# Sparse attention mixer: other projection order, compression moved into the attention's first iterations

## The chip, the cores and the metric

One core of a Trainium2 chip runs the whole program. The metric is the device time of one execution in microseconds, as a median over runs. The engines are TensorE (PE, its weight loads PEld), VectorE (DVE), ScalarE (ACT), GpSimd (POOL) and SyncE (SP), which here only issues DMAs.

## The reference, cut to what matters

Two blocks run one after the other on 512 tokens of width 1024; all is fp32. The second block has two layers. The second layer's mixer is the sparse one (`nsa_mixer`), and the change lies in it:

```python
q, kc, vc, ks, vs, kw, vw, gates = split(x @ w_in)      # 16 heads of 64; 4 groups of keys and values
k_cmp = partial_rope(compress(kc, w_ck1, w_ck2, pe), cmp_end)    # 31 compressed keys per group
v_cmp = compress(vc, w_cv1, w_cv2, pe)
# compress: blocks of 32 tokens at stride 16, flattened to 2048, silu(blocks @ w1) @ w2, hidden width 256
o_cmp = softmax(q k_cmp, masked) v_cmp
o_slc = causal attention over the selected blocks       # 8 blocks exist, up to 16 are taken: all of them
o_win = causal attention over a window of 512           # all tokens
o = g0 * o_cmp + g1 * o_slc + g2 * o_win
return o @ w_out
```

## The kernel before

**Weights.** All weights pass as slabs of 1 MB through a ring of 5 slots, in the order of `weight_order`. `Weights.send` (L181) issues them on SP's queue. A slab that needs a used slot waits for the semaphore that frees it, and everything behind it in SP's queue waits too. In the projections a slab is split into a high part (`S.hi`, ScalarE, L201) and a low part (`S.lo`, VectorE, L205), and each product is three matmuls. The slab is free once its low part is made.

**Projections** (`nsa_project`). 16 tiles of 128 features by 512 tokens, 24 matmuls each: 8 query tiles ("rope", from slabs `n_nq`), 4 tiles of compressed keys and values ("flat"), 4 tiles of the other keys ("rope"). A rope tile is copied by ScalarE, rotated by a matmul with `swap` (L2789) and combined by VectorE. A flat tile gets its offsets from VectorE (`kc_out`). Then come the gates (`g_done`) and the token-major values (L2804). SP's program is `W.send(sp)`, then 32 copies that lay the tokens of the flat tiles pairwise into `kpair` (L2893), then 8 copies of the keys into the other 64 partitions (L2900); the stage ends when all have landed.

**Compression** (`nsa_compress`). A stage of its own. ScalarE issues its constants. TensorE makes the hidden layer in four parts (L2937, 64 records in all, as every fp32 matmul leaves two), transposes it (L2948), makes the compressed keys (L2959), rotates them (L2963) and makes the compressed values (L2967). ScalarE applies Silu and copies; VectorE replicates the values' hidden layer (`h1v`, L3004) and rotates the keys.

**Attention** (`nsa_attention`). Semaphores are recycled, with a barrier, ahead of it. It is one software pipeline over 64 units (8 head pairs, 2 kinds of keys, 4 query blocks in the order 3, 2, 1, 0, so 512, 384, 256 and 128 keys wide). TensorE's iteration `it` does the scores of unit `it` (L3086, causal mask added by L3089), the transposes of unit `it - 3` (L3099) and the value product of unit `it - 4` (L3118). VectorE takes the maximum (L3204) and scales (L3216), ScalarE takes the exponential (L3166) and copies the transposes. The scores of unit `it` need the exponentials of unit `it - 2`. The compressed attention runs beside the first units: half a query block of compressed scores in each of iterations 0 to 7 (8 matmuls, 16 records, L3131), its softmax on VectorE and ScalarE, and its transposes in iterations 8 to 11 (L3142). Its product is added at the first head pair's end, in iteration 12 (L3107). The buffers `p` and `pT` lie in `xT` and `gb`.

Of the kernel before, what the change touches and what calls it, by code (L numbers as in the profile page):

```python
# [19 lines left out]
ALU = mybir.AluOpType  # L20
# [3 lines left out]
P = 128  # L24
# [214 lines left out]
class Program:  # L239
# [94 lines left out]
    def weight_order(self):  # L334
# [2380 lines left out]
    def nsa(self, xT, gb, next_loads):  # L2715
# [3 lines left out]
        with ExitStack() as at:  # L2719
# [12 lines left out]
            self.nsa_compress(m)  # L2732
# [3 lines left out]
    def nsa_project(self, m):  # L2736
# [3 lines left out]
        with self.new_stage() as ctx:  # L2740
# [19 lines left out]
            tiles = [("rope", *x) for x in rope] + [("flat", *x) for x in flat] + [("rope", *x) for x in rope2]  # L2760
# [3 lines left out]
            S = Split(W, nc, ws, self.n_nq + self.n_nkv + [self.n_gate] + self.n_nv, [2048] * 8 + [KD * 48] + [2048] * 2,  # L2764
# [119 lines left out]
            def _(sp):  # L2884
# [19 lines left out]
    def nsa_compress(self, m):  # L2904

        nc, ps, W, A = self.nc, self.ps, self.W, self.A
        with self.new_stage() as ctx:
            sb = self.sb
            C4 = NG * NCMP
            hs = sb(ctx, "cm_hs", [P, 2, 256])  # L2910
            h1 = sb(ctx, "cm_h1", [P, 2, C4])
            h1v = sb(ctx, "cm_h1v", [P, 2, NG, 4, 32])
            w2k = sb(ctx, "cm_w2k", [P, 2, P])
            w2v = sb(ctx, "cm_w2v", [P, 2, 64])
            raw = sb(ctx, "cm_raw", [P, C4])
            t1 = sb(ctx, "cm_t1", [P, NG, NCMP])
            cs = sb(ctx, "cm_cs", [P, 2 * NCMP])
            swap = sb(ctx, "cm_swap", [P, P])
            loaded, h_done, h_out, turned, h1_out, rep_done, k_done, k_out, sw_done, v_done, v_out, zeroed, own = self.sems(
                "cm", "loaded", "h_done", "h_out", "turned", "h1_out", "rep_done", "k_done", "k_out", "sw_done", "v_done", "v_out",  # L2920
                "zeroed", "own")
            w2 = A["nsa_w_cmp_k2_2"][0].rearrange("(k p) d -> p k d", p=P)
            loads = [(w2k[:, :, 0:64], w2), (w2k[:, :, 64:128], w2),
                     (w2v[:], A["nsa_w_cmp_v2_2"][0].rearrange("(k p) d -> p k d", p=P)),
                     (cs[:, 0:NCMP], self.const(2, "coscmp")), (cs[:, NCMP:2 * NCMP], self.const(2, "sincmp")),
                     (swap[:], self.const(2, "swap"))]
            block = ctx.enter_context(nc.Block())

            @block.tensor
            def _(pe):  # L2930
                def hidden(kv, q):

                    n = self.n_cmp[kv][q]
                    W.arrived(pe, n)
                    w = slab_view(8, 256)(W.slot(n))
                    for k in range(8):
                        ins = nc.tensor.matmul(ps[:, kv, 0:256], m["kpair"][kv][q][:, P * k + q:P * k + q + P], w[:, k, :],  # L2937
                                               start=(q == 0 and k == 0), stop=(q == 1 and k == 7))
                    if q == 0:
                        W.retire(n, ins)  # L2940
                    else:
                        ins.then_inc(h_done, 1)
                        W.retired_by(n, h_done, kv + 1)

                def turn(kv):
                    pe.wait_ge(h_out, kv + 1)
                    for k in range(2):
                        ins = nc.tensor.transpose(ps[:, 2 + kv, P * k:P * (k + 1)], hs[:, kv, P * k:P * (k + 1)], self.ident[:])  # L2948
                    ins.then_inc(turned, 1)

                hidden(0, 0)
                hidden(0, 1)
                hidden(1, 0)
                turn(0)
                hidden(1, 1)
                pe.wait_ge(loaded, 16 * len(loads))
                pe.wait_ge(h1_out, 1)
                for k in range(2):
                    ins = nc.tensor.matmul(ps[:, 4, 0:C4], w2k[:, k, :], h1[:, k], start=(k == 0), stop=(k == 1))  # L2959
                ins.then_inc(k_done, 1)  # L2960
                turn(1)
                pe.wait_ge(k_out, 1)
                nc.tensor.matmul(ps[:, 6, 0:C4], swap[:], raw[:], start=True, stop=True).then_inc(sw_done, 1)  # L2963
                pe.wait_ge(rep_done, 1)
                for g in range(NG):
                    for k in range(2):
                        ins = nc.tensor.matmul(ps[:, 5, 64 * g:64 * g + 64], h1v[:, k, g].rearrange("p h n -> p (h n)"),  # L2967
                                               w2v[:, k, :], start=(k == 0), stop=(k == 1))
                ins.then_inc(v_done, 1)

            @block.scalar
            def _(act):
                for to, frm in loads:
                    act.dma_start(to, frm).then_inc(loaded, 16)
                act.wait_ge(h_done, 1)
                nc.scalar.activation(hs[:, 0], ps[:, 0, 0:256], ACT.Silu).then_inc(h_out, 1)
                act.wait_ge(turned, 1)
                nc.scalar.copy(h1[:].rearrange("p k (g n) -> p (k g) n", g=NG),
                               ps[:, 2, 0:256].rearrange("p (k n) -> p k n", n=32)[:, :, 0:NCMP]).then_inc(h1_out, 1)
                act.wait_ge(h_done, 2)  # L2980
                nc.scalar.activation(hs[:, 1], ps[:, 1, 0:256], ACT.Silu).then_inc(h_out, 1)
                act.wait_ge(k_done, 1)
                nc.scalar.copy(raw[:], ps[:, 4, 0:C4]).then_inc(k_out, 1)
                act.wait_ge(zeroed, 2)
                act.wait_ge(v_done, 1)
                for hh in range(4):
                    r = slice(32 * hh, 32 * hh + 32)
                    nc.scalar.copy(m["vc"][r, :, 64 * hh:64 * hh + 64], ps[r, 5, 0:256].rearrange("p (g d) -> p g d", g=NG))\
                        .then_inc(v_out, 1)

            @block.gpsimd
            def _(pool):
                nc.gpsimd.memset(h1v[:], 0.0).then_inc(zeroed, 1)
                nc.gpsimd.memset(m["vc"][:], 0.0).then_inc(zeroed, 1)

            @block.vector
            def _(dve):
                link = Chain(dve, own)
                V = nc.vector
                dve.wait_ge(loaded, 16 * len(loads))  # L3000
                dve.wait_ge(zeroed, 2)
                dve.wait_ge(turned, 2)
                for k in range(2):
                    ins = V.tensor_copy(h1v[:, k, :, :, 0:NCMP], ps[:, 3, P * k:P * (k + 1)].rearrange("p (g n) -> p g n", g=NG)[:, :, 0:NCMP]  # L3004
                                        .unsqueeze(2).broadcast_to([P, NG, 4, NCMP]))
                    if k:
                        ins.then_inc(rep_done, 1)
                    else:
                        link(ins)
                dve.wait_ge(k_out, 1)  # L3010

                def by4(x):
                    return x.rearrange("p (g n) -> p g n", g=4)

                def table(i):
                    return cs[:, i * NCMP:(i + 1) * NCMP].unsqueeze(1).broadcast_to([P, 4, NCMP])

                link(V.tensor_tensor(t1[:], by4(raw[:]), table(0), ALU.mult))
                dve.wait_ge(sw_done, 1)
                link(V.tensor_tensor(m["kcT"][:], by4(ps[:, 6, 0:C4]), table(1), ALU.mult))  # L3020
                link(V.tensor_tensor(m["kcT"][:], m["kcT"][:], t1[:], ALU.add))

            @block.sync
            def _(sp):
                W.send(sp)

    def nsa_attention(self, m):

        nc, ps, W = self.nc, self.ps, self.W
        with self.new_stage() as ctx:
# [28 lines left out]
            def banks_free(pe):  # L3063
# [9 lines left out]
                return free  # L3073

            @block.tensor
            def _(pe):
                pe.wait_ge(masked, 2)
                for it in range(N + 5):
                    if it < N:
# [43 lines left out]
                    if it < 2 * TT:  # L3123
# [3 lines left out]
                        elif i:  # L3127
                            pe.wait_ge(c_read, i)
# [173 lines left out]
```

## Time and profile before

| | us |
|---|---|
| median of 3 runs | 2194.31 |
| lowest and highest run | 2191.86, 2195.71 |
| the profiled execution | 2189.66 |
| its span | 2187.8 |
| TensorE busy in it | 1989.5 (91%) |
| VectorE, ScalarE busy in it | 1359.1, 956.5 |
| sparse mixer, projections | 1477 to 1619.65 |
| sparse mixer, compression | 1619.65 to 1642.87 |
| sparse mixer, attention's 64 units | 1642.87 to about 1829 |

Times in the trace are microseconds from the start of the span. The granted clock of TensorE (PEclk) is 1.00 at 2.4 GHz and 0.50 at 1.2 GHz; a stretch between them holds both levels. Busy TensorE time is made of modelled ends of pipelined matmuls, so a fully busy engine need not be at its peak.

### The profile page before, as it was taken

What the parts mean: (1) busy time and instruction counts of PE and PEld (TensorE: products, weight loads), DVE (VectorE), ACT (ScalarE), POOL (GpSimd) and SP (SyncE); (2) the same over time, 40 slices, a digit from 0 to 9 for tenths busy, and PEclk for the clock granted to TensorE, in tenths of its full rate; (3) what the DMA queues carried; (4) which work ended last, traced back from release to release, by engine and by line L of the source; (5) the groups of instructions that cost most, each with busy time, mean ns of one, the idle gap of its engine ahead of it and who ended that gap; (6) DMA issues with size and microseconds to landing.
All of it is one profiled execution on the core that took longest, in us unless ns stands there. A gap on an engine that the chain in (4) does not pass through costs nothing. (4 is left out here: it accounts for less than half of the span.)

```text
span 2187.8 us, 29543 instructions
## 1 busy us (share of the span) xinstructions
PE 1989.5 (91%) x11864; PEld 1654.0 (76%) x11864; DVE 1359.1 (62%) x1896; ACT 956.5 (44%) x1405; POOL 146.9 (7%) x209
## 2 busy tenths in 40 slices
PE   5998997988999999899996999959978999799996
PEld 5888887977999878687675888847766667678884
DVE  7974553626554455532438999874506773789997
ACT  5563335321110100433437777742114884577773
POOL 3442000000000000000012000100000000200010
PEclk9999998998999999999997999989997999799998
DMA  7433111314232122232043999942260001299993
GB/s 216 110 76 107 59 59 39 117 49 97 78 111 82 59 96 78 84 96 77 32 152 119 406 390 381 389 138 81 94 161 3 21 21 59 87 359 391 387 386 145
DMA packets 176327, 322.37 MB, mean 147 GB/s; under 512 B 46736, under 2 KB 112976, under 8 KB 176192
## 3 DMA queue, kind: packets, MB, share of 16 engines
q1 hardware_dynamic: 148464, 282.92, 37.1%
q0 software_dynamic: 11488, 31.28, 4.4%
q10 hardware_dynamic: 16240, 6.29, 1.1%
q8 instruction: 95, 1.56, 0.3%
q14 instruction: 40, 0.33, 0.1%
HBM read 299.41 MB, written 17.89 MB: 145 GB/s over the span
## 5 line engine op out<-in xcount | busy, mean ns | idle before, releaser
L2289 PE MATMUL ps<-m_ws,m_xbT 128*128 128x512 f32 x1344 | 314.5, 390 | 0.0
L2289 PEld LDWEIGHTS ps<-m_ws,m_xbT 128*128 128x128 f32 x1344 | 251.9, 188 | 52.1
L2520 DVE TENSOR_TENSOR m_ws<-ring,m_ws 128x2048 fp32r<-128x2048 f32 x112 | 256.1, 2289 | 28.6 <-ACT m_ws L2369 23.3
L1630 PE MATMUL ps<-ffT,ff_ws 128*128 128x264 f32 (+1 forms) x1056 | 241.6, 324 | 4.4 <-DVE ff_ws L433 4.4
L2369 ACT CAST m_ws<-ring 128x2048 fp32r<-128x2048 f32 x112 | 213.0, 1906 | 36.4 <-PE ps L2331 29.8
L1630 PEld LDWEIGHTS ps<-ffT,ff_ws 128*128 128x128 f32 x1056 | 176.8, 190 | 20.2 <-DVE ff_ws L433 4.5
L1630 PE MATMUL ps<-ffT_lo,ff_ws 128*128 128x264 f32 (+1 forms) x528 | 170.3, 322 | 0.0
L2331 PE MATMUL ps<-m_ws,m_hT 128*128 128x512 f32 x672 | 167.2, 398 | 0.0
L2517 DVE TENSOR_TENSOR m_ws<-ring,m_ws 128x2048 fp32r<-128x2048 f32 x56 | 128.2, 2289 | 20.2 <-ACT m_ws L2367 20.2
L2331 PEld LDWEIGHTS ps<-m_ws,m_hT 128*128 128x128 f32 x672 | 122.2, 188 | 23.6
L460 PE MATMUL ps<-fd_ws,fd_xs 128*128 128x512 f32 x528 | 121.9, 393 | 6.7 <-DVE fd_xs L433 6.7
L2367 ACT CAST m_ws<-ring 128x2048 fp32r<-128x2048 f32 x56 | 107.0, 1910 | 46.5 <-PE ps L2289 35.3
L460 PEld LDWEIGHTS ps<-fd_ws,fd_xs 128*128 128x128 f32 x528 | 100.4, 190 | 28.2 <-DVE fd_xs L433 7.1
L1656 ACT COPY ff_a<-ps 128x528 f32<-128x528 f32 x22 | 13.2, 601 | 228.3 <-PE ps L1630 228.3
L1305 PE MATMUL ps<-hT,mx_ws 128*128 128x264 f32 x512 | 103.6, 295 | 8.4 <-PEq L265 5.4
L1630 PEld LDWEIGHTS ps<-ffT_lo,ff_ws 128*128 128x128 f32 x528 | 100.6, 191 | 8.2
L379 PE MATMUL ps<-nxh,np_ws 128*128 128x512 f32 (+1 forms) x272 | 92.9, 416 | 5.9 <-DVE np_ws L205 5.9
L1305 PEld LDWEIGHTS ps<-hT,mx_ws 128*128 128x128 f32 x512 | 82.5, 193 | 9.1 <-DVE mx_ws L205 5.6
L205 DVE TENSOR_TENSOR mx_ws<-ring,mx_ws 128x2048 fp32r<-128x2048 f32 x25 | 57.2, 2290 | 49.4 <-ACT mx_ws L201 49.3
L205 DVE TENSOR_TENSOR gp_ws<-ring,gp_ws 128x2048 fp32r<-128x2048 f32 (+1 forms) x17 | 37.0, 2174 | 79.1 <-ACT gp_ws L201 79.0
L429 DVE CAST ff_ws<-ring 128x2048 fp32r<-128x2048 f32 x22 | 26.9, 1224 | 84.8 <-PE ps L1630 76.1
L796 PE MATMUL ps<-hT,mx_ws 128*128 128x264 f32 x384 | 75.0, 291 | 4.2 <-ACT qkT L872 3.6
(550 smaller groups left out, 4087.8 us busy)
## 6 DMA issues: line engine op xcount, KB each, us to landing
ring<-in_moe_w_gate SPq DMA_DIRECT2D x112, 512.0 KB, 5.6
ring<-in_moe_w_up SPq DMA_DIRECT2D x112, 512.0 KB, 7.4
ring<-in_moe_w_down SPq DMA_DIRECT2D x56, 1024.0 KB, 8.0
ring<-in_w_up SPq DMA_DIRECT2D x22, 1024.0 KB, 5.0
ring<-in_w_in SPq DMA_DIRECT2D x16, 1024.0 KB, 6.6
ring<-in_gla_w_in SPq DMA_DIRECT2D x12, 1024.0 KB, 5.3
ring<-in_w_down SPq DMA_DIRECT2D x11, 1024.0 KB, 6.2
ring<-in_nsa_w_in SPq DMA_DIRECT2D x10, 1024.0 KB, 7.9
```

What stands on the lines that cost most here:

```text
L205: self.nc.vector.tensor_tensor(self.part(q, 1), self.W.slot(self.slabs[q])[:, 0:self.sizes[q]], self.ws[:, q % self.slots, 0, 0:self.sizes ...
L379: ins = self.nc.tensor.matmul(out, w[a][:, k, col:col + m], x[b][:, k].bitcast(F32R), start=(k == 0 and a == b), stop=(k == n - 1 and a == 1))
L460: ins = self.nc.tensor.matmul(self.ps[:, 2 * t + hf, :], xs[:, i % 2, a, kk, P * t:P * (t + 1)].bitcast(F32R), w[b][:, kk, hf * 512:hf * 5 ...
L796: ins = nc.tensor.matmul(ps[:, b + hf, 0:HALF], w[wa][:, k, (i % 2) * P:(i % 2) * P + P], (hT, hlo)[xa][:, k, a:e].bitcast(F32R), start=(k ...
L1305: ins = nc.tensor.matmul(ps[:, 6 + hf, 0:HALF], wt[wa][:, k, (i % 2) * P:(i % 2) * P + P], (hT, hlo)[xa][:, k, a:e].bitcast(F32R), start=( ...
L1630: ins = nc.tensor.matmul(ps[:, bank, 0:b - a], w[j][:, k, s * P:(s + 1) * P], x[l][:, k, a:b], start=(k == 0 and j == l), stop=(k == KD - ...
L2289: ins = nc.tensor.matmul(ps[:, it % 2, :], xbT[:, blk % 2, a, 4 * half + k, :].bitcast(F32R), v[b][:, k, :], start=(half == 0 and k == 0 a ...
L2331: ins = nc.tensor.matmul(ps[:, 3 + 2 * (blk % 2) + hf, :], hT[:, u % 2, a, P * k:P * (k + 1)].bitcast(F32R), v[b][:, k, 512 * hf:512 * hf ...
L2367: nc.scalar.copy(part(q, 0), x).then_inc(hi_done, 1)
L2369: nc.scalar.copy(part(q, 0).rearrange("p (k j w) -> p j k w", k=4, j=2), x.rearrange("p (j k w) -> p j k w", k=4, j=2)).then_inc(hi_done, 1)
L2517: ins = V.tensor_tensor(part(q, 1), x, ws[:, q % SPLITS, 0], ALU.subtract)
L2520: ins = V.tensor_tensor(o, x.rearrange("p (j k w) -> p j k w", k=4, j=2), x0, ALU.subtract)
```

## The change

The flat tiles and their slabs come first in the projections, the other keys second, the queries last. SP's copies of the keys wait for rope tiles 1 to 4, no longer 9 to 12.

`nsa_compress` is gone. Its hidden layer is TensorE's first work in the attention; the compressed keys are made behind unit 0's scores, their rotation behind unit 1's and the compressed values behind unit 2's. ScalarE's copies of the compressed values stand at the head of its iteration 3; VectorE's part stands at the head of its iteration 2. The compressed scores take one whole query block in each of iterations 3 to 6, one half ahead of the transposes and the other at the iteration's end. The small buffers lie in `gb`, except four with constants.

```diff
+        self.n_nkv = [self.fm_slabs(w, c, 1)[0] for c in (1024, 1280, 1536, 2048)]
         self.n_nq = self.fm_slabs(w, 0, 4)
-        self.n_nkv = [self.fm_slabs(w, c, 1)[0] for c in (1024, 1280, 1536, 2048)]
...
-            self.nsa_compress(m)
             self.recycle_semaphores()
             self.nsa_attention(m)
...
-            tiles = [("rope", *x) for x in rope] + [("flat", *x) for x in flat] + [("rope", *x) for x in rope2]
+            tiles = [("flat", *x) for x in flat] + [("rope", *x) for x in rope2] + [("rope", *x) for x in rope]
...
-                        sp.wait_ge(rope_done, 8 + 2 * j + i + 1)
+                        sp.wait_ge(rope_done, 2 * j + i + 1)
...
+            gb = m["gb"][:].rearrange("p a c -> p (a c)")
+            hs = gb[:, 0:512].rearrange("p (v c) -> p v c", v=2)
+            h1v = gb[:, 512:1536].rearrange("p (k g h n) -> p k g h n", k=2, g=NG, h=4)
...
+            C0 = 3
...
             @block.tensor
...
+                hidden(0, 0)
+                hidden(0, 1)
+                hidden(1, 0)
+                turn(0)
+                hidden(1, 1)
                 pe.wait_ge(masked, 2)
                 for it in range(N + 5):
...
+                    if it == 0:
+                        pe.wait_ge(k_loaded, 16 * len(k_loads))
+                        pe.wait_ge(h1_out, 1)
+                        for k in range(2):
+                            ins = nc.tensor.matmul(ps[:, 6, 256:256 + C4], w2k[:, k, :], h1[:, k], start=(k == 0), stop=(k == 1))
+                        ins.then_inc(k_done, 1)
+                    elif it == 1:
+                        turn(1)
+                        pe.wait_ge(k_out, 1)
+                        nc.tensor.matmul(ps[:, 6, 0:C4], swap[:], raw, start=True, stop=True).then_inc(sw_done, 1)
+                    elif it == 2:
+                        pe.wait_ge(rep_done, 1)
...
+                        ins.then_inc(v_done, 1)
+                    if C0 <= it < C0 + TT:
+                        compressed_scores(it - C0, 0)
...
-                    if it < 2 * TT:
...
+                    if C0 <= it < C0 + TT:
+                        compressed_scores(it - C0, 1)
...
             @block.scalar
+                for to, frm in k_loads:
+                    act.dma_start(to, frm).then_inc(k_loaded, 16)
+                act.dma_start(causal[:], self.const(2, "causal")).then_inc(loaded, 16)
...
+                act.wait_ge(h_done, 2)
+                nc.scalar.activation(hs[:, 1], ps[:, 7, 0:256], ACT.Silu).then_inc(h_out, 1)
+                act.wait_ge(k_done, 1)
+                nc.scalar.copy(raw, ps[:, 6, 256:256 + C4]).then_inc(k_out, 1)
                 for it in range(N + 7):
+                    if it == 3:
+                        act.wait_ge(zeroed, 2)
+                        act.wait_ge(v_done, 1)
...
+                        act.wait_ge(kc_done, 1)
...
             @block.vector
                 for it in range(N + 8):
+                    if it == 2:
+                        dve.wait_ge(zeroed, 2)
+                        dve.wait_ge(turned, 2)
...
-                    if it % 2 and it < 2 * TT:
-                        i = it // 2
+                    if C0 <= it < C0 + TT:
+                        i = it - C0
...
-                    if it >= 3 and it % 2 and it < 3 + 2 * TT:
-                        i = it // 2 - 1
+                    if C0 + 2 <= it < C0 + 2 + TT:
+                        i = it - C0 - 2
```

`compressed_scores(i, e)` holds the 8 matmuls and the waits of before (`c_even`, `c_read`); its first call also waits for the compressed keys and values:

```python
if e:
    pe.wait_ge(c_even, i + 1)
elif i:
    pe.wait_ge(c_read, i)
else:
    pe.wait_ge(kc_done, 1)
    pe.wait_ge(v_out, 4)
```

## Rows read from the trace of the kernel before

**Rows 1.** Windows: stretch, length; busy us of each engine (instructions), granted clock, DMA share, GB/s.

```profile
...
1477.00:1584.00 107.00, 106.95 (x434) 80.98 (x435) 54.72 (x65) 20.30 (x20) 0.06 (x1) 0.99 0.28 82
...
1609.00:1619.65 10.65, 0.14 (x2) 0.00 (x0) 0.00 (x0) 0.58 (x1) 0.00 (x0) 0.70 0.67 141
1619.65:1642.87 23.22, 19.39 (x90) 16.58 (x90) 2.12 (x5) 4.13 (x9) 1.84 (x3) 0.87 0.56 194
...
1646.03:1671.00 24.97, 24.97 (x105) 19.09 (x106) 10.99 (x26) 6.08 (x19) 0.00 (x0) 0.50 0.00 1
1671.00:1685.17 14.17, 14.17 (x138) 11.82 (x137) 11.44 (x31) 6.88 (x21) 0.00 (x0) 0.99 0.00 1
1685.17:1702.27 17.10, 14.93 (x118) 9.85 (x118) 13.26 (x35) 11.20 (x36) 0.00 (x0) 0.90 0.00 1
```

**Rows 2.** Timeline of SP's queue, end of the projections: start, duration, what, count.

```profile
...
1588.34 0.37 SPq L181 DMA_DIRECT2D ring<-in_nsa_w_out  x1
1588.76 23.62 SPq L2893 DMA_DIRECT2D xT<-no_o  x32
1612.42 5.11 SPq L2900 DMA_DIRECT2D nkd<-nkd  x8
```

**Rows 3.** Timeline, the projections' ScalarE and the compression.

```profile
...
1586.01 1.28 ACT L2825 ACT_TABLE_LOAD   x1
...
1587.30 0.59 ACT L2825 ACTIVATE nvsw<-ps 48x512 f32<-48x512 f32 x1
...
1619.69 12.48 PE L2937 MATMUL ps<-ring,xT 128*128 128x256 f32 x48 [10.55 <-PEq L265]
...
1632.23 3.62 PE L2937 MATMUL ps<-ring,xT 128*128 128x256 f32 x16
...
1636.89 1.39 DVE L3004 COPY cm_h1v<-ps 128x496 f32<-128x496 f32 x2 [48.58 <-PE ps L2948]
...
1638.33 2.00 PE L2967 MATMUL ps<-cm_w2v,cm_h1v 128*128 128x64 f32 x16 [1.21 <-DVE cm_h1v L3004]
...
1640.42 1.52 ACT L2988 COPY nvc<-ps 32x256 f32<-32x256 f32 x4 [3.84 <-PE ps L2967]
```

**Rows 4.** Timeline of the attention's start, units 0 and 1.

```profile
...
1646.03 2.08 PE L3086 MATMUL ps<-nkd,nqT 64*128 64x512 f32 x4 [5.70 <-DVE na_cb L3194]
...
1648.37 3.41 PE L3131 MATMUL ps<-nkcT,nqT 64*128 64x31 f32 x15
...
1649.81 0.69 ACT L3166 ACTIVATE xT<-ps,na_st 128x512 f32<-128x512 f32 x1 [4.32 <-DVE na_st L3204]
...
1655.06 0.88 DVE L3216 TENSOR_SCALAR xT<-xT,na_st 128x512 f32<-128x512 f32 x2
```

**Rows 5.** Timeline of TensorE in the attention, 1656 to 1712.

```profile
...
1662.91 1.92 PE L3099 MATMUL ps<-ident,xT 128*128 128x128 f32 x8
...
1671.57 1.09 PE L3118 MATMUL ps<-ln_gb,nvsw 128*64 128x128 f32 x16
...
1672.60 1.86 PE L3131 MATMUL ps<-nkcT,nqT 64*128 64x31 f32 x15
...
1682.46 1.04 PE L3099 MATMUL ps<-ident,xT 128*128 128x128 f32 x8
...
1693.68 0.63 PE L3142 MATMUL ps<-ident,xT 128*128 128x128 f32 x4 [2.17 <-ACT npcT L3175]
...
1695.39 1.12 PE L3118 MATMUL ps<-ln_gb,nvsw 128*64 128x128 f32 x8
...
1700.43 1.13 PE L3086 MATMUL ps<-nkd,nqT 64*128 64x512 f32 x4
```

**Rows 6.** Windows of 2 us in which the granted clock changed.

```profile
...
1640.00:1642.00 2.00, 0.33 (x3) 0.19 (x2) 0.00 (x0) 1.45 (x4) 0.00 (x0) 0.64 0.01 2
1670.00:1672.00 2.00, 2.00 (x17) 1.67 (x18) 1.86 (x6) 0.75 (x2) 0.00 (x0) 0.68 0.00 0
1694.00:1696.00 2.00, 2.00 (x17) 1.26 (x17) 1.90 (x5) 2.00 (x8) 0.00 (x0) 0.80 0.00 0
```

More of the change, by code:

```diff
@@ L2759, in nsa_project @@
             rope2 = [(self.n_nkv[2 + j], i, ("k", j, i)) for j in range(2) for i in range(2)]
-            tiles = [("rope", *x) for x in rope] + [("flat", *x) for x in flat] + [("rope", *x) for x in rope2]
+            tiles = [("flat", *x) for x in flat] + [("rope", *x) for x in rope2] + [("rope", *x) for x in rope]
             NT = len(tiles)
             nrope = [sum(t[0] == "rope" for t in tiles[:i]) for i in range(NT + 1)]
-            S = Split(W, nc, ws, self.n_nq + self.n_nkv + [self.n_gate] + self.n_nv, [2048] * 8 + [KD * 48] + [2048] * 2,
+            S = Split(W, nc, ws, self.n_nkv + self.n_nq + [self.n_gate] + self.n_nv, [2048] * 8 + [KD * 48] + [2048] * 2,
                       hi_done, lo_done, [(pr_done, 2 * i + 2) for i in range(8)] + [(g_done, 1)])
@@ L2902, in _ @@
                 sp.wait_ge(paired, 16 * 32)
[L2904 to L3025, printed above, removed]
@@ L3076, in _, with hidden, turn, compressed_scores @@
             def _(pe):
+                def hidden(kv, q):
+                    n = self.n_cmp[kv][q]
+                    W.arrived(pe, n)
+                    w = slab_view(8, 256)(W.slot(n))
+                    for k in range(8):
+                        ins = nc.tensor.matmul(ps[:, 6 + kv, 0:256], m["kpair"][kv][q][:, P * k + q:P * k + q + P], w[:, k, :],
+                                               start=(q == 0 and k == 0), stop=(q == 1 and k == 7))
+                    if q == 0:
+                        W.retire(n, ins)
+                    else:
+                        ins.then_inc(h_done, 1)
+                        W.retired_by(n, h_done, kv + 1)
+                def turn(kv):
+                    pe.wait_ge(h_out, kv + 1)
+                    for k in range(2):
+                        ins = nc.tensor.transpose(ps[:, 4 + kv, P * k:P * (k + 1)], hs[:, kv, P * k:P * (k + 1)], self.ident[:])
+                    ins.then_inc(turned, 1)
+                def compressed_scores(i, e):
+                    if e:
+                        pe.wait_ge(c_even, i + 1)
+                    elif i:
+                        pe.wait_ge(c_read, i)
+                    else:
+                        pe.wait_ge(kc_done, 1)
+                        pe.wait_ge(v_out, 4)
+                    r = slice(64 * e, 64 * e + 64)
+                    for u in range(NH // 2):
+                        ins = nc.tensor.matmul(ps[:, 7, 256 * e + 32 * u:256 * e + 32 * u + NCMP], qT[r, u, P * i:P * (i + 1)],
+                                               kcT[r, u // 2, :], start=True, stop=True)
+                    ins.then_inc(c_scored if e else c_even, 1)
+                hidden(0, 0)
[3 more added lines that the diff above has]
+                hidden(1, 1)
                 pe.wait_ge(masked, 2)
@@ L3090, in _ @@
                         ins.then_inc(s_done, 1)
+                    if it == 0:
+                        pe.wait_ge(k_loaded, 16 * len(k_loads))
+                        pe.wait_ge(h1_out, 1)
+                        for k in range(2):
+                            ins = nc.tensor.matmul(ps[:, 6, 256:256 + C4], w2k[:, k, :], h1[:, k], start=(k == 0), stop=(k == 1))
[6 more added lines that the diff above has]
+                        pe.wait_ge(rep_done, 1)
+                        for g in range(NG):
+                            for k in range(2):
+                                ins = nc.tensor.matmul(ps[:, 7, 256 + 64 * g:256 + 64 * g + 64], h1v[:, k, g].rearrange("p h n -> p (h n)"),
+                                                       w2v[:, k, :], start=(k == 0), stop=(k == 1))
+                        ins.then_inc(v_done, 1)
+                    if C0 <= it < C0 + TT:
+                        compressed_scores(it - C0, 0)
                     n = it - 3
+                    if n == 0:
+                        pe.wait_ge(rep_done, 1)
                     if 0 <= n < N:
@@ L3120, in _ @@
                         ins.then_inc(pv_done, 1)
-                    if it < 2 * TT:
-                        i, e = divmod(it, 2)
-                        if e:
-                            pe.wait_ge(c_even, i + 1)
-                        elif i:
-                            pe.wait_ge(c_read, i)
-                        r = slice(64 * e, 64 * e + 64)
-                        for u in range(NH // 2):
-                            ins = nc.tensor.matmul(ps[:, 7, 256 * e + 32 * u:256 * e + 32 * u + NCMP], qT[r, u, P * i:P * (i + 1)],
-                                                   kcT[r, u // 2, :], start=True, stop=True)
-                        ins.then_inc(c_scored if e else c_even, 1)
-                    elif it < 3 * TT:
+                    if C0 <= it < C0 + TT:
+                        compressed_scores(it - C0, 1)
+                    elif 2 * TT <= it < 3 * TT:
                         i = it - 2 * TT
@@ L3148, in _ @@
             def _(act):
+                for to, frm in k_loads:
+                    act.dma_start(to, frm).then_inc(k_loaded, 16)
+                act.dma_start(causal[:], self.const(2, "causal")).then_inc(loaded, 16)
                 for to, frm in loads:
                     act.dma_start(to, frm).then_inc(c_loaded, 16)
-                act.dma_start(causal[:], self.const(2, "causal")).then_inc(loaded, 16)
-                for it in range(N + 7):
+                act.wait_ge(h_done, 1)
+                nc.scalar.activation(hs[:, 0], ps[:, 6, 0:256], ACT.Silu).then_inc(h_out, 1)
+                act.wait_ge(turned, 1)
+                nc.scalar.copy(h1.rearrange("p k (g n) -> p (k g) n", g=NG),
+                               ps[:, 4, 0:256].rearrange("p (k n) -> p k n", n=32)[:, :, 0:NCMP]).then_inc(h1_out, 1)
+                act.wait_ge(h_done, 2)
+                nc.scalar.activation(hs[:, 1], ps[:, 7, 0:256], ACT.Silu).then_inc(h_out, 1)
+                act.wait_ge(k_done, 1)
+                nc.scalar.copy(raw, ps[:, 6, 256:256 + C4]).then_inc(k_out, 1)
+                for it in range(N + 7):
+                    if it == 3:
+                        act.wait_ge(zeroed, 2)
+                        act.wait_ge(v_done, 1)
+                        for hh in range(4):
+                            r = slice(32 * hh, 32 * hh + 32)
+                            nc.scalar.copy(vc[r, :, 64 * hh:64 * hh + 64], ps[r, 7, 256:512].rearrange("p (g d) -> p g d", g=NG))\
+                                .then_inc(v_out, 1)
+                        act.wait_ge(kc_done, 1)
                     n = it - 3
@@ L3167, in _ @@
                                                  accum_out=st[:, it % 4, 2 + e:3 + e]).then_inc(exped, 1)
-                    if it >= 2 and it % 2 == 0 and it < 2 + 2 * TT:
-                        i = it // 2 - 1
+                    if C0 < it <= C0 + TT:
+                        i = it - C0 - 1
                         act.wait_ge(c_shifted, i + 1)
@@ L3199, in _, with by4, table @@
                 for it in range(N + 8):
+                    if it == 2:
+                        dve.wait_ge(zeroed, 2)
+                        dve.wait_ge(turned, 2)
+                        for k in range(2):
+                            ins = V.tensor_copy(h1v[:, k, :, :, 0:NCMP], ps[:, 5, P * k:P * (k + 1)].rearrange("p (g n) -> p g n", g=NG)[:, :, 0:NCMP]
+                                                .unsqueeze(2).broadcast_to([P, NG, 4, NCMP]))
+                            if k:
+                                ins.then_inc(rep_done, 1)
+                            else:
+                                link(ins)
+                        def by4(x):
+                            return x.rearrange("p (g n) -> p g n", g=NG)
+                        def table(i):
+                            return cs[:, i * NCMP:(i + 1) * NCMP].unsqueeze(1).broadcast_to([P, NG, NCMP])
+                        dve.wait_ge(k_loaded, 16 * len(k_loads))
+                        dve.wait_ge(k_out, 1)
+                        link(V.tensor_tensor(by4(t1), by4(raw), table(0), ALU.mult))
+                        dve.wait_ge(sw_done, 1)
+                        link(V.tensor_tensor(kcT[:], by4(ps[:, 6, 0:C4]), table(1), ALU.mult))
+                        V.tensor_tensor(kcT[:], kcT[:], by4(t1), ALU.add).then_inc(kc_done, 1)
                     if it < N:
@@ L3255, in _ @@
             def _(pool):
+                nc.gpsimd.memset(h1v, 0.0).then_inc(zeroed, 1)
+                nc.gpsimd.memset(vc[:], 0.0).then_inc(zeroed, 1)
+                pool.wait_ge(h_done, 2)
                 for i in range(TT):
```

13 lines of the change are left out of this document (12 added, 1 removed).

## The prediction

> **What bounds the kernel here.** I looked first at the page for the share of each engine: TensorE leads, but a share over the whole span says nothing of one stage. I then cut the sparse mixer into stretches and read each one's busy time, granted clock and DMA share [rows 1]. In the projections TensorE is busy 106.95 of 107.00 us. Then come 10.65 us in which it has none, at a DMA share of 0.67; then the compression, with TensorE busy in 19.39 of 23.22 us; then the attention, whose first 25 us run wholly at a granted clock of 0.50.
>
> The DMA queue of SP says what the 10.65 us are [rows 2]. SP's 32 copies that pair the compressed tokens are issued from 1588.76, one every 0.74 us, and the 8 copies of the keys into the other half of the partitions follow, until 1617.5. TensorE is through at 1609; the stage ends on SP. The copies start right behind the slab of `nsa_w_out`, the last that `W.send` sends, and it waits for the split of the last projection slab.
>
> Third, the timeline of the compression [rows 3] and of the attention's start [rows 4]. The value chain ends the compression: 1.39 us of VectorE, 2.00 of TensorE, 1.52 of ScalarE. The first score matmul runs at 1646.03. TensorE is then the bound until the pipeline's unit 8 (1685.17), as it is busy in 24.97 of 24.97 and 14.17 of 14.17 us [rows 1], and it pays for compressed scores: 16 records of 64x31 per half block, about 3.2 us at the half clock, 1.86 at full [rows 4, 5].
>
> **The reorder of the projections: 0.** The same 16 tiles, the same slabs and the same splits run in another order. `sp.wait_ge(kc_out)` will be satisfied 50 us earlier, but the pair copies stand in SP's queue behind `W.send(sp)`, whose last send still waits for `S.lo(dve, 10)`, which ends at 1588.3. That comes behind the gate product and TensorE's last tile, neither of which moves. So 32 and 8 copies are issued from 1588.8 as now. At the start no wait is new: the constants that the flat tiles need had all landed when the first rope tile passed the same wait. Bounds -1 to +1 us for the ends of the pipeline.
>
> **One stage boundary less, its wait for constants hidden.** The compression ends at 1641.94 (last ScalarE copy); TensorE's next matmul comes at 1646.03. Of these 4.1 us about 0.9 are the boundary, which now moves ahead of the compression and stays; the rest was the bf16 mask waiting for a DMA issued only then, and will lie under the 16 us of hidden matmuls. I put the start of the hidden matmuls 0.7 us later (bounds 0 to 0.9): 1620.4. The queue of ScalarE gets three more small DMAs before its first Silu, some 1.3 us at 0.45 each; they end near 1625.7, the table near 1627, and the hidden layer is not done before 1629. Hidden and cost: 0.
>
> **From the hidden layer to the first compressed score.** All 64 records take 16.2 us as before (1619.69 to 1635.85), so they end at 1636.5. Then, step by step:
> - TensorE: unit 0's scores with mask 1.4 us at full clock, key product 0.5 (k_done 1638.5), unit 1's scores 1.2, transposes and swap 0.7, until 1640.4.
> - ScalarE: second Silu, raw copy (to 1638.9), a table load of 1.28 to 1640.2 [rows 3], unit 0's two exponentials with their accumulator reads 1.45 [rows 4], to 1641.7. TensorE waits for these before unit 2's scores.
> - VectorE: unit 0's scaling 1.3 (0.88 and two small operations, [rows 4]), to 1643.0, then the value copies 1.39, to 1644.4; TensorE's value product 2.00 (up to 3.2 at half clock), ScalarE's four copies 1.52 [rows 3].
> The key chain, three small operations on VectorE, is done before that. So the first compressed scores start at 1648.6 to 1649.3; I take 1649.0. Before it was 1648.4. Queued behind the waits are unit 2's maximum, unit 2's exponential and all later scores. What is gained is that the scores of units 0 to 3 are already done, about 5 us of half-clock TensorE time.
>
> The trace shows a load of 1.28 us and the next activation 0.01 us behind it [rows 3]. The Trainium skill (ScalarE: Activation LUTs, What ACT_TABLE_LOAD costs) adds a drain of about 1.38 us to each switch; by it the sum would be up to 1.4 us higher, as this load moves from beside a DMA wait onto the chain.
>
> **Iterations 3 to 7, where the clock decides.** TensorE now does in four iterations what it did in eight: 8 half blocks of compressed scores, units 4 to 7's scores, 28 transposes, 40 value-product records. Summed from [rows 4, 5], with the narrower scores in proportion to the 512-wide ones:
> - full clock: 8 x 1.86 + 4.35 (scores and masks) + 28 x 0.13 + 40 x 0.07 = about 26 us;
> - half clock: 8 x 3.2 + 7.6 + 28 x 0.23 + 40 x 0.14 = about 45 us.
> Before, the same work ran at half clock until about 1671 and at full clock to 1685.17. What did the rows show ahead of a change of clock [rows 5, 6]? It fell in 1640:1642, with the small value product just over, and in 1694:1696, after a wait of 2.17 us and a few transposes. It did not rise through 25 us in which TensorE was busy without a gap, mostly on 31-column records. It rose in 1670:1672, when unit 4's 512-wide scores and six transposes had run together. In the new order TensorE has short work between 1640.4 and 1648.6 (unit 2's scores, the value product, unit 3's scores, with waits of 1 to 1.5 us between), so I expect the clock to fall there. Then whole blocks of 16 compressed matmuls surround each dense piece. The first transposes and value product of iteration 4 (22 records of 128 columns in a row) should raise it near 1667; in iterations 5 and 6 the dense pieces get shorter (384, then 256 wide) while the sparse ones don't, so I expect it to fall again part of the time. To the end of iteration 4's value product at half clock: 3 x 3.2 + 1.85 + 2.4 + 1.4 + 2.1 = 17.3 us; the rest is 16 us at full, 27 at half, and I take 21.5. Unit 8's scores start at 1649.0 + 17.3 + 21.5 = 1687.8, 2.6 us later than before. VectorE keeps up: for twelve units and the whole compressed softmax it was busy 10.99 + 11.44 + 13.26 = 35.7 us [rows 1], of which I count some 26 in iterations 3 to 8, beside 30 us or more of TensorE.
>
> Beside this, one rule for the weights. A half block's 16 loads took 1.86 us at full and 3.2 us at half clock. The Trainium skill (TensorE: Matmul & The Clock Gate, LDWEIGHTS) gives a load as its columns over 1.2, 107 ns for 128, whatever the gate grants: 1.7 us a half block. By it the half-clock path would be 12 us shorter and the forecast about 5 us lower. The trace doesn't agree: the same records are slower at half clock, so the sum goes by the rows.
>
> **The tail, iterations 8 to 12.** Before: 17.10 us, TensorE busy 14.93, with the wait of 2.17 us for ScalarE, which itself was behind VectorE (busy 13.26 of 17.10), and a granted clock of 0.90, which is 3.4 us at half [rows 1, 5]. The compressed softmax is now done by iteration 8, one earlier, and the longer iterations before it leave VectorE no backlog. TensorE's own sum at full clock is 15.1; I take 15.6, a gain of 1.5 (bounds 0 to 2). After that the steady units and everything behind them are the same code.
>
> **Sum.** 0 + 2.6 - 1.5 = +1.1 us on an execution of 2189.66 us (2187.8 of span, 1.9 around it): 2190.8. The median of the runs is 4.65 us above that execution, so I put 2195.4 us. Within 0.2% (4.4 us) this measurement can't tell from no change.
>
> **The rivals.**
> - The clock stays half through iterations 3 to 7: 1649.3 + 45 = 1694, less 0.8 in the tail: +8 us, 2202. For it: 25 us of busy compressed scores at 0.50, and the blocks are twice as long now. Against: dense pieces did raise it. It decides once about four fifths of what follows iteration 4's value product run at half clock. Chance 0.22.
> - The clock stays or comes back early, at the first transposes: 1648.6 + 26 = 1674.6, a tail as before: -10.6 us; half of that if it comes at unit 4's scores. For it: in 1671 to 1685 it stayed full with compressed scores between units. Against: the idle pieces before 1648.6. Chance 0.15.
> - The reorder does bring the copies forward, out of the 10.65 us: up to -10 us. The program order of SP speaks against it. Chance 0.05.
> - A new wait: VectorE's second iteration holds the compression's copies ahead of unit 2's maximum. If the chain is late by 5 us (a slower value product, the second table load on the path) the result is +6. Chance 0.08.
> - The forecast's mixture, between -4.4 and +4.4 us: 0.50.
>
> **Range.** From 2186 (most of the early-clock case) to 2203 (the half-clock case with 1 us of scatter). Faster 0.20, same 0.50, slower 0.30.
>
> **What would show it.** SP's pair copies at 1588.8 again, and 10 us without TensorE: step one right. Compressed scores starting within 1.5 us of 1649. The granted clock: low from about 1644, back near 1667, low in parts until 1685. Unit 8's scores (the first with pc transposes behind them) within 4 us of 1688, and less than 1 us of wait among those transposes. I am wrong if the copies move, or if the clock holds one level through the whole of iterations 3 to 7.

## The result, and the profile after

The changed kernel takes 2200.88 us in the median of 6 runs (2195.86 to 2202.15), the kernel before 2193.44 us (2191.46 to 2195.71, 6 runs). The ratio is 1.0032, with a 95% interval of 1.0021 to 1.0043: slower by 7.4 us. It lies in the range, at the half-clock rival (2202, given a chance of 0.22) and not at the likeliest case (2195.4).

The profiled execution took 2195.86 us, its span 2193.7. The windows below cut it at these events: last projection matmul to first hidden matmul; from there to the compressed product of iteration 12; then that stretch in its parts, to the first compressed score; to the scores of unit 8; to the compressed product of iteration 12; then two windows, one in which a change of clock was forecast and one in which it was seen.

```profile
1607.66:1619.35 11.69, 0.01 (x1) 0.04 (x1) 0.01 (x1) 0.58 (x1) 0.04 (x1) 0.69 0.62 131
1619.35:1709.62 90.27, 85.51 (x446) 67.76 (x447) 38.95 (x98) 29.60 (x85) 3.80 (x6) 0.68 0.16 52
1619.35:1647.84 28.49, 24.50 (x114) 19.38 (x115) 9.12 (x23) 9.00 (x22) 3.80 (x6) 0.86 0.50 163
1647.84:1694.24 46.40, 46.40 (x221) 39.13 (x221) 17.21 (x40) 10.04 (x29) 0.00 (x0) 0.50 0.00 1
1694.24:1709.62 15.38, 14.62 (x114) 9.25 (x113) 12.62 (x37) 10.56 (x35) 0.00 (x0) 0.89 0.01 2
1662.00:1668.00 6.00, 6.00 (x35) 5.28 (x35) 0.00 (x0) 2.81 (x7) 0.00 (x0) 0.50 0.00 0
1696.00:1698.00 2.00, 2.00 (x14) 1.55 (x14) 1.90 (x6) 1.54 (x6) 0.00 (x0) 0.61 0.00 0
```

The kernel before went from its hidden layer to that product in 1702.27 - 1619.69 = 82.58 us, this one in 90.27, so the stretch costs 7.7 us. The same window of the kernel before:

```profile
1619.69:1702.27 82.58, 73.46 (x446) 57.32 (x447) 38.62 (x98) 29.57 (x85) 3.80 (x6) 0.77 0.17 57
```

TensorE's idle time in it fell by 4.4 us and its busy time rose by 12.1, with the same number of records: the merge did take waits away, but the work got slower. The loss lies in the fourth row: 46.40 us in which TensorE never pauses, at a granted clock of 0.50. The kernel before needed 36.80 us from its first compressed score to unit 8 (1648.37 to 1685.17), 9.6 us less. The tail, the fifth row, gives 1.7 us of that back. Ahead of it TensorE's idle time grew from 10.55 us (1609.14 to 1619.69) to 11.69. Elsewhere the changed execution is shorter, by 1.75 us ahead of the projections and by 1.45 us behind the product, where the change touches nothing. So the spans are 5.9 us apart and not 9, and stretches are compared below.

SP's queue is as [rows 2] had it; the copies start right behind the last slab, 112.0 us after the projections' first matmul (111.7 before):

```profile
1586.86 0.37 SPq L181 DMA_DIRECT2D ring<-in_nsa_w_out  x1
1587.27 24.18 SPq L2892 DMA_DIRECT2D xT<-no_o  x32
1611.49 5.12 SPq L2899 DMA_DIRECT2D nkd<-nkd  x8
```

The merged chain, to set beside [rows 3, 4], in the timeline of TensorE and ScalarE (L3019 scores, L3038 value product, L3001 compressed scores):

```profile
1636.85 0.92 PE L3019 MATMUL ps<-nkd,nqT 64*128 64x384 f32 x4
...
1640.04 0.70 PE L3019 MATMUL ps<-nkd,nqT 64*128 64x256 f32 x4 [1.60 <-ACT xT L3130]
...
1642.64 3.44 PE L3038 MATMUL ps<-cm_w2v,ln_gb 128*128 128x64 f32 x16 [1.68 <-DVE ln_gb L3168]
...
1647.84 3.59 PE L3001 MATMUL ps<-nkcT,nqT 64*128 64x31 f32 x16 [0.71 <-ACT nvc L3114]
```

```profile
1637.24 1.28 ACT L3130 ACT_TABLE_LOAD   x1
1638.54 0.69 ACT L3130 ACTIVATE xT<-ps,na_st 128x512 f32<-128x512 f32 x1
```

TensorE waits three times, 1.60, 1.68 and 0.71 us; the value product already runs at half clock for most of its length (3.44 us, 2.00 before). Then iteration 4 and the first scores of unit 8, to set beside [rows 5]: transposes and value product follow each other without a gap and the compressed scores behind them take as long as those ahead.

```profile
1659.01 3.62 PE L3001 MATMUL ps<-nkcT,nqT 64*128 64x31 f32 x16
1662.56 1.54 PE L3053 MATMUL ps<-ident,xT 128*128 128x128 f32 x6
1664.03 1.98 PE L3072 MATMUL ps<-ln_gb,nvsw 128*64 128x128 f32 x16
...
1671.25 3.62 PE L3001 MATMUL ps<-nkcT,nqT 64*128 64x31 f32 x16
...
1694.24 2.08 PE L3019 MATMUL ps<-nkd,nqT 64*128 64x512 f32 x4
...
1697.73 1.09 PE L3072 MATMUL ps<-ln_gb,nvsw 128*64 128x128 f32 x16
```

### The profile page after: what moved, and what is told of

It is laid out like the page before. It is cut to its first block and busy times, and to the rows that moved or that the text cites. A ratio compares the mean times of both kernels' runs of the same rounds, so it can differ in the third digit from the quotient of the medians.

```text
span 2193.7 us, 29535 instructions
## 1 busy us (share of the span) xinstructions
PE 2002.8 (91%) x11864; PEld 1665.8 (76%) x11864; DVE 1357.6 (62%) x1896; ACT 956.6 (44%) x1405; POOL 151.8 (7%) x209
## 5 line engine op out<-in xcount | busy, mean ns | idle before, releaser
L1656 ACT COPY ff_a<-ps 128x528 f32<-128x528 f32 x22 | 13.2, 600 | 228.2 <-PE ps L1630 228.2
```

## The experiments

Each was timed against the kernel before on the same chip, but not all on one chip; two of them are compared by their ratios. "Idle" is the time from the last projection matmul to the first hidden one, "to the product" that from there to the compressed product of iteration 12, both of the profiled execution.

| kernel | ratio to before (95%) | idle | to the product | clock in it |
|---|---|---|---|---|
| before | | 10.5 | 82.58 | 0.77 |
| changed | 1.0032 (1.0021 to 1.0043) | 11.7 | 90.27 | 0.68 |
| e1, order only | 1.0000 (0.9990 to 1.0010) | 10.4 | 82.77 | 0.77 |
| e2, merge only | 1.0037 (1.0024 to 1.0050) | 11.4 | 90.29 | 0.70 |
| e3, compact | 1.0038 (1.0025 to 1.0051) | 10.8 | 89.77 | 0.72 |
| e4, changed + dense | 1.0008 (0.9994 to 1.0023) | 11.3 | 83.74 | 0.88 |
| e5, changed + early copies | 0.9972 (0.9961 to 0.9982) | 1.5 | 87.89 | 0.71 |
| e6, before + early copies | 0.9955 (0.9941 to 0.9968) | 0.9 | 83.64 | 0.76 |
| e7, changed + diagonal keys | 0.9932 (0.9918 to 0.9945) | 11.6 | 70.11 | 0.84 |
| e8, changed + both | 0.9867 (0.9849 to 0.9885) | 1.5 | 65.24 | 0.90 |
| e9, before + both | 0.9909 (0.9893 to 0.9926) | 0.9 | 72.89 | 0.79 |

**e1 and e2: the change in its two halves.** e1 is the kernel before with the change's lines on `n_nkv`, `tiles`, `Split` and `rope_done`; e2 is the changed kernel with those lines as before.

```diff
-            tiles = [("rope", *x) for x in rope] + [("flat", *x) for x in flat] + [("rope", *x) for x in rope2]
+            tiles = [("flat", *x) for x in flat] + [("rope", *x) for x in rope2] + [("rope", *x) for x in rope]
```

> The kernel before with the new order of the projections alone (slabs, tiles and the copies' waits). Theory (the copies stand in SP's queue behind the last slab whatever the order): same as before, within 1 us; SP's pair copies are issued 111.5 to 112 us after the projections' first slab, about 24 us long, and TensorE again has nothing for 10.5 us ahead of the compression. Rival (the order costs or brings something by itself, at the pipeline's ends or in the copies): 2 us or more either way, and the copies at another place.

> The changed kernel with the old order of the projections: only the compression is moved. Theory (all of the loss is in iterations 3 to 7, which run wholly at half clock): slower than before by 7 us (6 to 9), granted clock 0.50 from about 1643 until the scores of unit 8. Rival (the loss needs the new order): as fast as before.

The order alone is worth nothing: ratio 1.0000, and its copies stand where the theory put them.

```profile
1591.32 0.37 SPq L181 DMA_DIRECT2D ring<-in_nsa_w_out  x1
1591.73 23.43 SPq L2893 DMA_DIRECT2D xT<-no_o  x32
```

The projections of that execution begin at 1480.02, so the copies start 111.7 us into them. The merge alone has the whole loss: 1.0037, and 90.29 us to the product. From its first compressed score to unit 8 it takes 46.40 us again, at 0.50 throughout (1647.46 to 1693.86).

**e3: the compressed scores packed together, no merge.** On the kernel before; VectorE's and ScalarE's conditions follow.

```diff
+                    if it < TT:
+                        compressed_scores(it, 0)
                     n = it - 3
...
-                    if it < 2 * TT:
...
+                    if it < TT:
+                        compressed_scores(it, 1)
+                    elif 2 * TT <= it < 3 * TT:
```

> The kernel before, with its compression stage, but a whole query block of compressed scores in each of iterations 0 to 3 in place of half a block in each of 0 to 7. Theory (what costs is that the compressed scores are packed together and so all run at half clock, before the dense work of the later units can raise it): 5 to 9 us slower than before, all 128 records of compressed scores at about 0.21 us each. Rival (the loss of the changed kernel is in its new chain, unit 2's maximum behind the compression's copies, and its 4 us of waits): no slower than before by more than 1 us, as this kernel has no such chain.

As the theory had it: 1.0038, 8 us, as much as the changed kernel loses, without its chain. The stretch of its compressed scores, and their group of records there:

```profile
1647.90:1682.85 34.95, 34.66 (x158) 31.26 (x158) 14.19 (x32) 7.09 (x21) 0.00 (x0) 0.50 0.00 1
```

```profile
L3084 PE MATMUL ps<-nkcT,nqT 64*128 64x31 f32 x128 | 28.9, 398 | 0.3
```

All 128 run at half clock, 28.9 / 128 = 0.226 us each; before, 1.86 us for 15 at full clock (0.124) was the price of the last four of the eight half blocks [rows 5]. An estimate from these two: the 64 records that ran at full clock before cost 0.10 us more each, 6.5 of the 7.2 us by which the stretch to the product grew; its idle time grew by 0.4 us. So packing the scores is enough for a loss of this size. That isn't proof that it is the only part of the changed kernel's.

**e4: dense work added.** Identity products are added, whose result the next matmul overwrites.

```diff
+                def dense(bank, n=1):
+                    for _ in range(n):
+                        nc.tensor.matmul(ps[:, bank, :], self.ident[:], vsw[:, 0, :], start=True, stop=True)
...
+                        if 3 <= it < 8:
+                            dense(2 * (it % 2))
...
+                        dense(7, 3)
                         pe.wait_ge(rep_done, 1)
...
+                            if n < 4 and not e:
+                                dense(4)
```

> The changed kernel with 12 idle products of the identity with a 512-wide tile added, whose result is overwritten (24 records of 128x512: three of the products in iteration 2, one ahead of the scores of iterations 3 to 7, one ahead of the transposes of units 0 to 3); nothing else changes. Theory (TensorE's granted clock sets iterations 3 to 7): the clock stays full, the added work costs 12 x 0.56 = 6.7 us, of which 1.7 lie in an existing wait, the rest runs in 26 us in place of 46: some 12 us faster than the changed kernel (8 to 16) and some 5 faster than the kernel before. Rival (the clock isn't what binds, or it doesn't answer to this work): slower than the changed kernel by 5 us at full or 10 at half clock.

Against the changed kernel, by the two ratios, it is 0.24% or some 5 us faster (the two intervals, 1.0021 to 1.0043 and 0.9994 to 1.0023, just touch), and 6.5 us shorter to the product, with 24 records of 512 columns more to do. The direction is the theory's, the size is not: 12 was expected. The windows of iterations 3 to 7 say why. They took 38.04 us in place of 46.40, and 10.24 of them were again at half clock:

```profile
1650.72:1688.76 38.04, 38.04 (x236) 27.09 (x237) 17.50 (x41) 9.38 (x29) 0.00 (x0) 0.87 0.00 1
1653.41:1663.65 10.24, 10.24 (x35) 6.38 (x33) 2.32 (x5) 1.88 (x6) 0.00 (x0) 0.50 0.00 1
1663.65:1688.76 25.11, 25.11 (x186) 18.45 (x187) 14.08 (x32) 7.50 (x23) 0.00 (x0) 1.00 0.00 1
```

In this one execution the same 16 records of compressed scores stand at both levels of the clock:

```profile
1655.51 3.62 PE L3005 MATMUL ps<-nkcT,nqT 64*128 64x31 f32 x16
...
1668.14 1.97 PE L3005 MATMUL ps<-nkcT,nqT 64*128 64x31 f32 x16
```

Behind iteration 7 the gain shrinks again: the way to the product takes 17.93 us in place of 15.38, at a granted clock of 0.81 and with two waits for ScalarE, 2.0 us together. Against the kernel before it isn't told from no change.

**e5 and e6: the copies that the reorder was to bring forward.** SP's program sends slabs only up to a point, issues each set of copies as soon as its tiles are there, and sends the rest behind.

```diff
-                W.send(sp)
+                held = W.held
                 for kv in range(2):
+                    W.held = (self.n_nq[3], self.n_nv[0])[kv]
+                    W.send(sp)
                     sp.wait_ge(kc_out, 2 * kv + 2)
...
+                W.held = self.n_nv[0]
+                W.send(sp)
                 for j in range(2):
...
+                W.held = held
+                W.send(sp)
```

e6 does this on the kernel before, with the slabs that its order asks for.

> The changed kernel with SP's queue put in another order: the pair copies of keys and then of values go out as soon as their flat tiles are there, between the sends of the slabs, and the copies of the other keys after them; the last slabs are sent behind. Theory (the reorder of the projections brought nothing because the copies stood behind the last slab's send): the time in which TensorE has nothing ahead of the hidden layer falls from 11.7 us to about 2, and the kernel is 9 to 10 us faster than the changed kernel. Rival (the copies then hold up slabs, or their 24 us of issue only move): TensorE waits for a split in the projections by as much.

> The kernel before with the same early copies in its old order of projections (queries first): the flat tiles are done some 65 to 80 us into the projections, so 24 us of copies and 5 us of key copies still fit before TensorE ends. Theory (what matters is SP's order, not the projections'): 8 to 10 us faster than before as well, TensorE idle about 1.5 to 3 us ahead of the compression. Rival (the new order of the projections is needed for it): 3 us or less.

```profile
1610.16:1611.67 1.51, 0.01 (x2) 0.03 (x1) 0.00 (x1) 0.58 (x1) 0.04 (x1) 1.00 0.00 0
```

```profile
1609.30:1610.23 0.93, 0.00 (x1) 0.03 (x1) 0.00 (x0) 0.59 (x1) 0.04 (x1) 1.00 0.00 0
```

The idle time falls to 1.51 us in e5 (first fence) and 0.93 in e6 (second). No slab comes late: TensorE's waits for splits in the projections are 5.9 and 1.5 us in both, as before. e5 is 0.6% or 13 us faster than the changed kernel, more than the 10.2 us of idle time: with the gap gone the clock doesn't fall ahead of the hidden layer, and from that to the first compressed score e5 takes 26.1 us in place of 28.5. e6 gains 9.6 us in the gap without the new order and is 10 us faster than before, though its stretch to the product is 1.1 us longer. SP's order was what mattered.

**e7: fewer, fuller records.** The compressed keys of a group stand twice in a tile `kbd` of 64 columns, in rows 0 to 63 for the first head of a pair and in rows 64 to 127 for the second, zeros elsewhere.

```diff
-                    r = slice(64 * e, 64 * e + 64)
                     for u in range(NH // 2):
-                        ins = nc.tensor.matmul(ps[:, 7, 256 * e + 32 * u:256 * e + 32 * u + NCMP], qT[r, u, P * i:P * (i + 1)],
-                                               kcT[r, u // 2, :], start=True, stop=True)
-                    ins.then_inc(c_scored if e else c_even, 1)
+                        ins = nc.tensor.matmul(ps[:, 7, 64 * u:64 * u + 64], qT[:, u, P * i:P * (i + 1)], kbd[:, u // 2, :],
+                                               start=True, stop=True)
+                    ins.then_inc(c_scored, 1)
```

> The changed kernel with the compressed keys laid out as two diagonal blocks of 64 columns (one head of a pair in each half of the partitions), so one matmul of all 128 rows by 64 columns serves both heads: 64 records of compressed scores in place of 128, and one VectorE read in place of two. Theory (iterations 3 to 7 are bound by TensorE at half clock on records that cost the same whatever they do): 4 x 3.3 = 13 us less at half clock; with some of it at full clock up to 18, then VectorE binds: 12 to 18 us faster than the changed kernel, 5 to 10 faster than before. Rival (VectorE or the chain of waits binds there): 5 us or less.

It did more than expected: 0.9932, 15 us faster than before and 22 faster than the changed kernel. An estimate of its parts: 64 records fewer at 0.226 us are 14.5 us, and the rest goes with the clock. The edit also puts a block's scores into one piece and halves VectorE's reads of them, so it doesn't single out the records' form. A whole query block of compressed scores takes what half of one took at half clock, and behind iteration 4's transposes and value product the clock is full again:

```profile
1650.30 3.52 PE L2999 MATMUL ps<-cm_kbd,nqT 128*128 128x64 f32 x16
...
1657.36 1.98 PE L3068 MATMUL ps<-ln_gb,nvsw 128*64 128x128 f32 x16
1659.27 2.10 PE L2999 MATMUL ps<-cm_kbd,nqT 128*128 128x64 f32 x16
...
1681.31 0.63 PE L3083 MATMUL ps<-ident,xT 128*128 128x128 f32 x4 [2.49 <-ACT npcT L3135]
```

From 1669 on TensorE waits for ScalarE, which is behind VectorE (busy 17.37 us of the 20.29 from 1669.13 to the product, TensorE 15.38): the bound has moved there.

**e8 and e9: both edits, with and without the change.** e8 is the changed kernel with the edits of e5 and e7. e9 is the kernel before with those of e6 and e7 and the blocks in iterations 0 to 3 as in e3.

> The two edits together on the changed kernel. Both theories: the gains add, as one lies ahead of the compression and the other in iterations 3 to 7: 21 to 28 us faster than the changed kernel, 14 to 20 faster than before. If they share a cause (the clock's state at the start of the attention) the sum falls short.

> The kernel before, with its own compression stage and its order of projections, and with the early copies, the diagonal keys and one whole block of compressed scores in each of iterations 0 to 3: what the two edits give without the change. Theory (moving the compression into the attention is worth something as soon as its compressed scores don't hold the clock down, since it spares the wait for the mask, the compression's tail and the half-clock scores of units 0 to 3): from the hidden layer to unit 12's compressed product some 78 us, 13 more than with the change; 2172 to 2178 us in all, 16 to 22 faster than before, against 31. Rival (the move is worth nothing by itself): within 4 us of the kernel with both edits and the change.

```profile
1611.46:1676.70 65.24, 57.98 (x383) 43.73 (x383) 38.78 (x95) 29.25 (x85) 4.05 (x7) 0.90 0.22 72
```

```profile
1609.31:1682.20 72.89, 63.36 (x382) 48.02 (x383) 38.20 (x95) 29.54 (x85) 4.04 (x7) 0.79 0.20 65
```

e8 (first fence, hidden layer to product) takes 2161.86 us, ratio 0.9867 (0.9849 to 0.9885): 29 us faster than before, the best of all. The gains add, 13 and 22 us against 36 for both, and pass the 28 I had put as the most. e9 (second fence) is 0.9909, 20 us faster than before, and its stretch is 7.6 us longer than e8's; by the two ratios it is some 9 us slower. So with both edits in, the kernel with the moved compression is ahead, by less than the 13 us that I had expected (78 us for e9's stretch): e9's clock came back at 1653.4, in the last of its four blocks and not behind it. This isn't the worth of the move by itself. e9 runs its first three blocks at half clock (3.62 us each), and so again the work from 1664 to 1670, next to two waits for ScalarE of 1.44 and 1.21 us; and the two kernels also differ in the order of the projections and in the iterations that hold the blocks.

## Why the prediction held in its range and missed in its likeliest case

**The reorder, 0: right, and shown.** e1 gives 1.0000; the copies stayed behind the last slab, and e5 and e6 take them out from there.

**The boundary, +0.7 (0 to 0.9): right.** From the last key copy's issue to the first hidden matmul it grew from 2.16 to 2.74 us. Idle time rose by 1.1 us in all, as the issue of the 32 copies took 0.6 us longer (24.18 for 23.62 us), which the forecast didn't have.

**Hidden layer to first compressed score, 1649.0 - 1620.4 = 28.6 us: right.** It took 28.49. The waits at unit 2 and at the value product are where they were put. Two of its parts missed against each other: the value product began 23.3 us behind the first hidden matmul and not 24.0, and took 3.44 us, more than the 3.2 put as its most. The load of the table cost 1.28 us, and the exponential began 0.02 us behind it. The drain of about 1.38 us that the Trainium skill adds to a switch (ScalarE: Activation LUTs, What ACT_TABLE_LOAD costs) doesn't show in this trace, on either side of the load.

**Iterations 3 to 7, 17.3 + 21.5 = 38.8 us: this is the step that failed.** The two ends of the sum were 26 and 45 us; the stretch took 46.40, all at half clock. By the prediction's own sign (the clock holds one level through the whole of iterations 3 to 7) it was wrong here, and unit 8's scores came at 1694.24, 6 us from the 1688 that it named. What failed is the sentence that iteration 4's 22 records in a row should raise the clock near 1667. They ran (1.54 + 1.98 us), and 1662:1668 shows 0.50 throughout. The clock rose only in 1696:1698, with unit 8's 512-wide scores and the transposes behind them, the same kind of work that went ahead of its rise in [rows 6]. To the end of iteration 4's value product it took 18.1 us for the 17.3 of the sum; the rest took 28.3 us, where the forecast, with the clock back for part of it, had 21.5. The rival's mechanism, blocks twice as long and all at half clock, is what e3 shows by itself. The half-clock end of the sum, 45 us, was itself 1.4 us low, mostly by the four half blocks ahead of the transposes: they held TensorE for 3.55 us each and not 3.2. The records cost what [rows 4] said, 3.59 and 3.62 us for 16. By the weight-load rule of the Trainium skill (TensorE: Matmul & The Clock Gate, LDWEIGHTS) a half block would cost an estimated 1.7 us at either clock. This trace again doesn't agree.

**The tail, 15.6 us: right in size, in part by luck** (15.38, with a wait of 0.76 us in place of 2.17). e2 took 15.38 us as well, at a granted clock of 0.99, with TensorE busy for 13.18 and waiting 2.2 for ScalarE. So TensorE's own sum at full clock was 13.2 us and not 15.1, and the changed kernel filled the time at half clock (0.89 over the tail) and not at full. VectorE was no bound in iterations 3 to 7: busy 17.21 of 46.40 us.

**The sum.** With 46.4 for 38.8 the forecast of +1.1 becomes +8.7, and the timed difference is 7.4 us. e4 and e7 show on the chip that the stretch answers to what TensorE is given to do; that the clock is the cause of its length rests on the same records at 0.50 and 1.00, in e4 within one execution. Which property of the records raises the clock (columns, rows, or how they follow each other) was not taken apart: e4 and e7 change several at once.

## What to carry to other kernels

Before moving small matmuls beside other work, ask at which granted clock they and their neighbours will run. Here packing the same 128 records more tightly cost 8 us with 0.4 us of idle time added, and halving their number with fuller ones gave back 22. A reorder of compute doesn't bring forward a transfer that stands in an in-order queue behind a send with a later wait. Read that queue first: here 10 us were in it, in either order. And a move that loses can end up 7 us ahead once the thing that made it lose is repaired, so the parts are to be tried apart and together.

## What the runs showed of the hardware that was not expected

Twenty-two records of 128x128 and 128x64 weights without a gap, 3.5 us long, did not raise the granted clock from 0.50 in the changed kernel. In e7, beside compressed records of 128 rows and 64 columns, it rose at the end of the same pieces (0.62 in 1658:1660, then 1.00). Nor does the same work always bring it back at the same record: with unit 8's scores at 1694.24 in the changed kernel and at 1693.86 in e2, whose attention is the same, the window 1694:1696 shows 0.50 in the first and 0.98 in the second. TensorE was busy without a pause for 46.40 us at half clock. And with a gap of 1.5 us in place of 11.7 the clock stayed full into the hidden layer (granted 1.00 in the gap of e5, 0.69 in the changed kernel's).
